# A selective scan with one output product a head, and four output projections with seven products in place of eight

**Trace summary.** How to read it: one execution, slowest core, us unless ns; L and a number is a source line. 1 busy time by engine, 2 the same in 40 slices (tenths; PEclk the granted TensorE clock), 3 DMA queues, 4 the chain that set the end, 5 groups by cost and what they waited for, 6 DMA issues and landing times. The chain is left out here.

```text
span 2301.0 us, 38918 instructions
## 1 busy us (share of the span) xinstructions
PE 2161.9 (94%) x15984; PEld 1590.0 (69%) x15984; DVE 1149.3 (50%) x2424; ACT 549.4 (24%) x1127; POOL 106.3 (5%) x130
## 2 busy tenths in 40 slices
PE   8999989999999899999997999999889999889996
PEld 8987889888999744444786865555557567754653
DVE  5666244316665459998676853121140555344212
ACT  1232531201220110013550231000031766220101
POOL 0000034001112000000000001000000000000000
PEclk9999999999999999999999999999989999999998
DMA  9543357245899412222418447899932222269997
GB/s 286 165 146 110 128 164 238 95 148 201 294 350 378 128 42 83 83 75 72 143 46 271 162 167 295 344 364 388 381 129 67 74 92 74 110 281 395 387 419 294
DMA packets 240852, 464.25 MB, mean 202 GB/s; under 512 B 14002, under 2 KB 194916, under 8 KB 215972
## 3 DMA queue, kind: packets, MB, share of 16 engines
q1 hardware_dynamic: 218180, 402.24, 49.2%
q0 software_dynamic: 12672, 46.14, 5.0%
q10 hardware_dynamic: 9824, 13.38, 1.8%
HBM read 412.58 MB, written 49.15 MB: 201 GB/s over the span
## 5 line engine op out<-in xcount | busy, mean ns | idle before, releaser
L2610 PE MATMUL bank<-hn,weights 128*128 128x512 f32 x640 | 276.3, 593 | 1.9 <-ACT hn L494 1.6
L2610 PEld LDWEIGHTS bank<-hn,weights 128*128 128x128 f32 x640 | 121.0, 190 | 156.0 <-issue 149.2
L2665 DVE SCALAR_TENSOR_TENSOR conv_sum<-mixer_then_weights_ahead,vec,conv_sum 128x572 f32<-128x572 f32 x240 | 174.8, 798 | 0.0
L668 PE MATMUL bank<-u,weights 128*128 128x256 f32 x768 | 170.8, 379 | 0.8 <-PEq L244 0.8
L4574 PE MATMUL bank<-hn,weights 128*128 128x512 f32 (+1 forms) x512 | 169.2, 488 | 0.0
L668 PEld LDWEIGHTS bank<-u,weights 128*128 128x128 f32 x768 | 144.8, 190 | 24.2 <-issue 5.5
L4574 PEld LDWEIGHTS bank<-hn,weights 128*128 128x128 f32 x512 | 96.0, 190 | 65.3 <-issue 58.4
L3775 PE MATMUL bank<-mixer_then_weights_ahead,hn 128*64 128x256 f32 (+1 forms) x1312 | 112.3, 346 | 0.0
L4140 DVE COPY hn<-bank 128x256 f32<-128x256 f32 (+1 forms) x38 | 14.4, 378 | 168.9 <-PE bank L3784 115.7
L3775 PEld LDWEIGHTS bank<-mixer_then_weights_ahead,hn 128*64 128x64 f32 (+1 forms) x1312 | 70.3, 127 | 34.8 <-issue 7.9
L3775 PE MATMUL bank<-weights,hn 128*64 128x256 f32 (+1 forms) x1024 | 83.8, 337 | 1.8 <-ACT hn L3965 1.4
(11 more groups left out here) (715 smaller groups left out, 3837.1 us busy)
## 6 DMA issues: line engine op xcount, KB each, us to landing
weights<-in_mod_w SPq DMA_DIRECT2D x48, 1024.0 KB, 8.0
weights<-in_w_in SPq DMA_DIRECT2D x36, 1024.0 KB, 5.3
token_rows<-o_b POOLq DMA_DIRECT2D x68, 512.0 KB, 7.1
weights<-in_moe_w_gate SPq DMA_DIRECT2D x28, 1024.0 KB, 15.2
weights<-in_moe_w_down SPq DMA_DIRECT2D x26, 1024.0 KB, 14.1
mixer_then_weights_ahead<-in_moe_w_up SPq DMA_DIRECT2D x24, 1024.0 KB, 20.4
weights_ahead<-in_moe_w_up SPq DMA_DIRECT2D x22, 1024.0 KB, 15.4
weights<-in_ab_w_in SPq DMA_DIRECT2D x20, 1024.0 KB, 5.3
```

The lines of the kernel that those rows point to most:

```text
L668: last = pe.matmul(bank(n), unit[:, k, m * P:(m + 1) * P], x(k), start=k == 0, stop=k == ktiles - 1)
L2610: last = pe.matmul(tile_bank(n)[:, :], unit[:, k, lane * P:(lane + 1) * P], hn[:, k, :], start=k == 0, stop=k == DC - 1)
L2665: ins = dve.scalar_tensor_tensor(s, x, w, s, ALU.mult, ALU.add)
```

**Timings so far.**

- median of 2 runs: 2305.39 us (2304.18 to 2306.59)
- profiled execution: 2303.23 us, span 2301.0 us
- granted TensorE clock, mean of the span: 0.976
- PE busy: 2161.9 us, 94%
- DVE / ACT / POOL busy: 1149.3 (50%) / 549.4 (24%) / 106.3 us (5%)
- w_proj_b, w_out: 465.5 to 494.4, 494.9 to 523.4 us
- PLE gate, HGRN output: 772.3 to 803.1, 1999.5 to 2028 us
- intra-chunk stage: 1123.4 to 1190.4 us
- recurrence stage: 1190.4 to 1241.8 us

**Computes.**

```python
merged = (jax.nn.sigmoid(gate_a) * (y_a @ w_proj_a[i])
          + jax.nn.sigmoid(gate_b) * (y_b @ w_proj_b[i]))
h = h + rms_norm(merged @ w_out[i], ln_post_mix[i])
...
h = h + jax.nn.sigmoid(h @ w_ple_gate[i]) * e
```

```python
xdt = (xs * dt[..., None])
to_end = jnp.exp(acum[:, :, -1:] - acum)
chunk_states = jnp.einsum("bcsgn,bcsgr,bcsgrp->bcgrpn", bc, to_end, xdt)
decay = jnp.exp(jnp.where(causal, acum[l] - acum[s], -jnp.inf))
cb = jnp.einsum("bclgn,bcsgn->bclsg", cc, bc)
y_diag = jnp.einsum("bclsg,bclsgr,bcsgrp->bclgrp", cb, decay, xdt)
y_off = jnp.einsum("bclgn,bcgrpn,bclgr->bclgrp", cc, s_in, jnp.exp(acum))
```

**Patch.**

**Projections.** The four projections run their first three units through `SevenNarrow` and the fourth as before: 3 x 28 products of 128 columns and 16 products of 256 columns in place of 64 products of 256 columns. DVE makes eight sums for the first unit and four for each other, ACT makes two copies and DVE four joins a unit; what was done to each tile out of a bank is done to pairs of tiles. `gated_add` is rewritten in the same way, with the sigmoid of a unit's pair behind the join.

**Intra-chunk stage.** dt moves into the exponent: the part before makes `log_weight` = ln(max(dt, 1e-37)) + `minus_a_sum` (one more operation on ACT, two on DVE), which replaces `minus_a_sum` as the bias. x·dt and the copy of C·B go. DVE adds the two directions' decay matrices, multiplies the sum once with C·B out of PSUM, and PE makes one product a head against x. `decay_cb` has three buffers and the arguments are made two steps ahead. Chunks 3, 4, 5 and 6 of the modulation run here.

**Recurrence stage.** POOL makes `x_to_end` (the first one already in the stage before) and adds the first half of each output to y. DVE decays the state before it waits for the chunk's state. Chunks 7 to 11 remain here, one at each of n=1, 3, 4, 5 and 6. SP loads weights for the modulation up to unit 20 in the stage before (14 before the change), and four units of the next projection at the end (2 before). DVE's scaling waits for POOL's addition of the step before (`first_added`), and POOL's `x_to_end` of n+2 waits for the state product of n (`s_ready`).

```diff
+class SevenProjection:
...
+    def tensor(self, pe):
+        for v in range(self.UNITS - 1):
+            self.seven.tensor(pe, v)
+        unit = self.feed.arrive(pe, (DC, WIDE))
+        for m in range(2):
+            for k in range(DC):
+                last = pe.matmul(self.last_bank(m), unit[:, k, m * P:(m + 1) * P], self.x[:, k, :], start=k == 0, stop=k == DC - 1)
+            last.then_inc(self.ready, 1)
...
+def project_by_seven(kit, x, sums, place, finish, finish_last, before=None):
...
+                by.vector_first_sums(dve)
+                for v in range(by.UNITS - 1):
+                    by.vector(dve, v, place(v))
+                    if finish is not None:
+                        by.joined(dve, v)
+                        finish(dve, s, v)
+                for m in range(2):
+                    dve.wait_ge(ready, by.last_ready(m))
+                    finish_last(dve, s, 2 * (by.UNITS - 1) + m, by.last_bank(m))
...
-            project(kit, lambda k: ob[:, k, :], DC, SEQ, [WIDE] * 4, add_b)
...
+            project_by_seven(kit, ob, None, tiles_b, add_pair, add_last)
+            project_by_seven(kit, merged, None, lambda v: ya[:, 2 * v:2 * v + 2, :], None, lambda e, s, n, ps: e.tensor_copy(ya[:, n, :], ps))
...
+                        dve.tensor_scalar(log_weight[:, :, :], dt[:, :, :], LEAST_WEIGHT, None, ALU.max).then_inc(bounded, 1)
...
+                        dve.wait_ge(logged, 1)
+                        v.by(dve.tensor_tensor(log_weight[:, :, :], log_weight[:, :, :], minus_a_sum[:, :, :], ALU.add))
...
+                        act.wait_ge(bounded, 1)
+                        act.activation(log_weight[:, :, :], log_weight[:, :, :], ACT.Ln).then_inc(logged, 1)
...
+            def x_to_end(pool, n):
+                d, k, t = order[n]
+                return pool.tensor_tensor(by_head(xe[d][:, :]), by_head(xt[:, t, :]), spread(toend[:, t, 16 * d:16 * d + 16], 16), ALU.mult)
...
+                    chunk_at = {4: 3, 6: 4, 8: 5, 12: 6}
...
-                        feed.run_part(sp, kit.mods_done, SLOTS, 2 * SLOTS + 2)
+                        feed.run_part(sp, kit.mods_done, SLOTS, 2 * 7 + SLOTS)
+
+                    @block.gpsimd
+                    def _(pool):
+                        x_to_end(pool, 0).then_inc(xe_ready, 1)
...
+                        for q in range(2):
+                            rows(q)
+                            c_b(q)
                         for q, (t, g) in enumerate(steps):
                             if q + 2 < len(steps):
-                                prepare(q + 2)
-                            if q == 4:
-                                pe.wait_ge(y_copied, q)
-                                modulate(kit, pe, cond, 3, early_chunk(3))
-                            pe.wait_ge(xdt_ready, q + 1)
-                            pe.wait_ge(m_ready, 2 * q + 2)
+                                rows(q + 2)
+                            pe.wait_ge(m_ready, q + 1)
                             if q >= 2:
                                 pe.wait_ge(y_copied, q - 1)
                             for j in range(4):
-                                for d in range(2):
-                                    at = (4 * g + j) * S_HD
-                                    last = pe.matmul(kit.bank[6 + q % 2][:, j * S_HD:(j + 1) * S_HD], m[:, q % 2, d, j, :],
-                                                     xdt[:, d, at:at + S_HD], start=d == 0, stop=d == 1)
+                                at = (4 * g + j) * S_HD
+                                last = pe.matmul(kit.bank[6 + q % 2][:, j * S_HD:(j + 1) * S_HD], m[:, q % 3, 0, j, :],
+                                                 xt[:, t, at:at + S_HD], start=True, stop=True)
                             last.then_inc(y_ready, 1)
+                            if q in chunk_at:
+                                if chunk_at[q] == 3:
+                                    pe.wait_ge(y_copied, q)
+                                modulate(kit, pe, cond, chunk_at[q], early_chunk(chunk_at[q]))
+                            if q + 2 < len(steps):
+                                c_b(q + 2)
...
+                        def args(q, d):
+                            dve.wait_ge(rows_ready, 2 * q + d + 1)
+                            if q >= 3:
+                                dve.wait_ge(y_ready, q - 2)
+                            dve.tensor_tensor(m[:, q % 3, d], kit.bank[2 + 2 * (q % 2) + d][:, :].rearrange("p (j n) -> p j n", j=4),
+                                              kit.c(("neg_f", "neg_r")[d]).unsqueeze(1).broadcast_to([P, 4, P]), ALU.add).then_inc(args_ready, 1)
...
+                        for q in range(len(steps)):
+                            dve.wait_ge(exp_ready, 2 * q + 2)
+                            dve.tensor_tensor(m[:, q % 3, 0], m[:, q % 3, 0], m[:, q % 3, 1], ALU.add).then_inc(added, 1)
+                            dve.wait_ge(cb_ready, q + 1)
+                            dve.wait_ge(added, q + 1)
+                            dve.tensor_tensor(m[:, q % 3, 0], m[:, q % 3, 0], kit.bank[q % 2][:, 0:P].unsqueeze(1).broadcast_to([P, 4, P]),
+                                              ALU.mult).then_inc(m_ready, 1)
                             if q + 2 < len(steps):
-                                x_dt(q + 2)
+                                args(q + 2, 0)
+                                args(q + 2, 1)
...
-                            act.copy(cb[:, q % 2, :], kit.bank[q % 2][:, 0:P]).then_inc(cb_copied, 1)
...
-                                    ins = act.activation(m[:, q % 2, d, j, :], m[:, q % 2, d, j, :], ACT.Exp, bias=minus_a_sum[:, t, at:at + 1])
+                                    ins = act.activation(m[:, q % 3, d, j, :], m[:, q % 3, d, j, :], ACT.Exp, bias=log_weight[:, t, at:at + 1])
...
-                chunks_at = {1: (4, 5), 2: (6,), 3: (7,), 5: (8, 9), 6: (10, 11)}
-                turned_at = {0: 0, 4: 1, 7: 2}
-                copies = lambda q: 2 + q
+                chunks_at = {1: (7,), 3: (8,), 4: (9,), 5: (10,), 6: (11,)}
+                turned_at = {0: 0, 2: 1, 7: 2}
+                copies = lambda q: 3 + q
...
-                        feed.run_part(sp, kit.mods_done, 2 * SLOTS + 2, 2 * LATER_CHUNKS, 2)
+                        feed.run_part(sp, kit.mods_done, 2 * 7 + SLOTS, 2 * LATER_CHUNKS, 4)
...
+                        x_to_end(pool, 1).then_inc(xe_ready, 1)
+                        for n, (d, k, t) in enumerate(order):
+                            if k:
+                                half = y[:, t, 0:512]
+                                pool.wait_ge(off_read, half_at(n, 0) + 1)
+                                if n >= 3:
+                                    pool.wait_ge(first_added, n - 2)
+                                pool.tensor_tensor(half, half, tmp[:, 0, :], ALU.add).then_inc(first_added, 1)
+                            if n + 2 < len(order) and order[n + 2][1] < NT - 1:
+                                pool.wait_ge(s_ready, n + 1)
+                                x_to_end(pool, n + 2).then_inc(xe_ready, 1)
...
-                        x_to_end(0)
                         for n, (d, k, t) in enumerate(order):
-                            if n + 1 < len(order):
-                                x_to_end(n + 1)
                             if k:
                                 for b in range(2):
                                     dve.wait_ge(off_ready, half_at(n, b) + 1)
+                                    if b == 0 and n >= 3:
+                                        dve.wait_ge(first_added, n - 2)
+                                    if b == 1 and n >= 3:
+                                        dve.wait_ge(second_added, n - 2)
                                     dve.tensor_tensor(by_head(tmp[:, b, :]), by_head(off_bank(n, b)[:, :]),
                                                       spread(eac[:, t, 16 * d + 8 * b:16 * d + 8 * b + 8], 8), ALU.mult).then_inc(off_read, 1)
-                                for b in range(2):
-                                    half = y[:, t, b * 512:(b + 1) * 512]
-                                    dve.wait_ge(off_read, half_at(n, b) + 1)
-                                    dve.tensor_tensor(half, half, tmp[:, b, :], ALU.add).then_inc(y_added, 1)
+                                if k < NT - 1:
+                                    v.link(dve, dve.tensor_tensor(by_head(state[:, d, :]), by_head(state[:, d, :]),
+                                                                  spread(etot[:, t, 16 * d:16 * d + 16], 16), ALU.mult))
                             if k < NT - 1:
                                 dve.wait_ge(s_ready, n + 1)
-                                if k:
-                                    v.link(dve, dve.tensor_tensor(by_head(state[:, d, :]), by_head(state[:, d, :]),
-                                                                  spread(etot[:, t, 16 * d:16 * d + 16], 16), ALU.mult))
```

(10 more changed lines are left out.)

243 lines of the change are left out of this document (146 added, 97 removed).

**Effect.** Change in run time: -1.4%.

The changed kernel takes 2273.09 us (2272.00 to 2274.17, 2 runs) against 2305.39; ratio 0.9864, 95% interval 0.9847 to 0.9880. Taken again with more runs it was 2275.06 (4 runs) against 2305.98 (13 runs), ratio 0.9865, 0.9850 to 0.9880. The forecast was 2275, with 2269 to 2286. The profiled execution took 2272.0, its span 2270.0, at a granted clock of 0.979.

A forecast was written before the change was run, and what follows sets the result against it. PE's own work was taken to bound these stages, except a wait for modulation weights late in the recurrence. -7.2 - 8.5 - 14.2 = -29.9 us from 2303.2 gives 2273.3; with 2.2 for the median, 2275, range 2269 to 2286.

The forecast's parts named there:

- Seven products: Four projections: 84 narrow and 16 wide products replace 64 wide ones, 1.8 us less each, -7.2 in all.
- The stall at the first unit: Projections: PE waits for DVE's sixth sum, ready at 3.70 us against 3.58 wanted; 0.3 charged with handing over.
- The intra-chunk step: Intra-chunk stage: 13 products take PE 2.91 us a step, PE longest by little; stage 58.5 against 67.0, -8.5.
- The end of the stage: Intra-chunk stage: last group costs 1.6 us, from 3.3 before, taking 1.84 of that as a wait that goes.
- The recurrence: Recurrence stage: 34.6 us of PE's list plus 2.6 for the lock, 37.2 against 51.4, -14.2.
- PE's share in POOL's lock: Recurrence: half of DVE's 5.4 us loss beside POOL taken as PE's, 2.6.
- POOL's lock: Recurrence: DVE operations with both inputs in SBUF slow beside POOL; ten at 0.54 us each lose 5.4.
- The rival: Recurrence: each of ten DVE operations waits for a whole POOL one, 11.8 us lost, 2287; 8%.
- The wait for weights: Recurrence: rival that PE's wait for modulation weights stays, 4.3 us comes back, 2279; 4%.
- No projection's clock fell for the sums: Projections: rival that PE waits for sums and its clock falls, 25.7 us more each at half clock, 2326; 2%.
- The part ahead (logarithm): Before the intra-chunk stage: the added logarithm costs nothing, as ACT idles 2.17 us; without that cover 0.9 at most.
- The sum: Whole kernel: -7.2 - 8.5 - 14.2 = -29.9 us, from the profiled 2303.2 to 2273.3.

**Why the prediction was right, point by point.**

- **Seven products** were forecast at 1.8 a projection, 7.2 in all. Measured: 1.74, 1.75, 1.75 where the clock was up, and 2.0 for the PLE gate; 7.2 in the stages and 6.5 (4.2 to 8.8) in the time. The stall at the first unit was there as charged: in w_proj_b DVE's sixth sum ended 3.70 us after its first began, and PE's next products began 0.06 later.
- **The intra-chunk step** was forecast at 2.91 and is 2.90. That PE sets it, closely followed by the others, is shown by its list without a wait and by the doubled outputs (3.80), and that the third buffer lets it, by its removal (3.95). The stage was forecast at 58.5 (its terms add to 58.4) and is 59.5: a chunk costs 2.03 and not 1.74, four times 0.29 = 1.2. The price came from a second chunk behind a first one; between other products a chunk costs more. The end of the stage was misread. The 1.84 us of wait stand ahead of the last group and not in its 3.3 us to the end, and they stayed: 1.88 now, with 1.06 ahead of the step before. The sum charged these two steps as PE's work, 2.91 each. They are DVE's and ACT's chain and took 2.34 and 2.99, so that the term came near by luck.
- **The recurrence** was forecast at 37.2 and is 37.6. The mechanism (chunks leave, the wait for their weights goes) is shown by putting them back: 49.96. The size came out right through errors that cancelled. I took 2.6 for PE's share in POOL's lock; PE waited 0.2. Against that stand two things that I had too low: up to the end of the second group 6.3 us in place of 5.7, at 0.57 of the clock, and the ten groups, five chunks and two transpose groups behind it, 29.3 us (1187.12 to 1216.46) in place of 27.1, since a group or a chunk took 0.1 to 0.2 more among others than in a row.
- **POOL's lock** is there nearly in full. DVE's decay begins at 1190.60 and ends at 1192.52, 1.08 after POOL's addition ended (1191.44), where its own length is 1.22; POOL's multiplication then ends 1.76 after the decay's end, where its own length is 1.90. So, but for 0.14, each waits for the other's whole instruction, as the Trainium skill, page "SBUF — State Buffer", section "Who interferes with whom", says. On DVE the price was right: its four decays and six additions grew by 4.7 us in all, where the prediction had 5.4. What failed was the half of it that was charged to PE. The rival failed in the same place: DVE had time to spare, and PE, with chunks in its list, hardly waited for it.
- **The other rivals.** The wait for weights did not stay. No projection's clock fell for the sums: the PLE gate's 0.90 was that of one profile; in the later ones it was 0.94 or 0.95, as before the change. The part ahead (logarithm) hides: the 320.19 up to the stage is the same in both first profiles, and where it was 322.6 to 322.9 later, that came with the logarithm and without it (322.86 with only the projections changed).
- **The sum** was -29.9 and the changed parts gave -28.0; the measured ratio says 31 with 28 to 35. The difference of the two first profiles (31.0 in the span) contains 3.8 that lie in stages nobody touched. That the first time came within 2 us of the forecast says nothing of the sum at that grain. The time tells more than the prediction allowed (2%, 46 us): its intervals are some 0.2% to either side.

What would have improved it: I priced a chunk where chunks stand in a row, and took a clock that had fallen as a price of the stage instead of asking for its cause, 3 us of waiting just ahead, of which a chunk placed two steps later removes 1.9.

**What to carry to other kernels.**

When TensorE's products are narrow, count products, not columns: 4 of 64 columns a step were worth as much as 4 of 128. Work that waits for a transfer is moved to where its transfer has already landed, and the engine that looks relieved by another part of a change may have had nothing to do with it: only putting one of the two back tells. And a wait of one or two microseconds on TensorE can be paid again behind it in clock. Here the 1.9 us ahead of the last outputs were so paid in each of seven profiles, and 1.06 us alone in one and not in two others. Filling such a wait, even with products that nobody reads, can shorten the next stage.

**What the runs showed of the hardware.**

- The granted clock is not tied to a place in the program: the same sixteen records took 3.69 us in one execution and 5.46 or 5.31 in others, at the start of the program; a chunk behind 1.06 us of waiting and one group of outputs took 1.96 in one kernel's profile, at 1.00 of the clock, and 3.33 in another's, at 0.56, with the same list up to there. The sum of the untouched parts of the program scattered by up to 8 us between executions, more than most effects studied here.
- A product of 64 columns costs what one of 128 does: 17 products took 3.79 us with eight of them so narrow and 13 took 2.90 with four, 0.223 each, beside 0.2236 for products of 128 columns alone.
- GpSimd's multiplication of 128x1024 takes 1.90 alone and 2.89 behind VectorE's decay; VectorE's 1.22 becomes 1.92 behind GpSimd's addition.
